# Order of the mean-square matmuls in the seven whole-width norms, and an early root on ScalarE

## The edit

On TensorE the matmuls on the seven-tile sum are issued for all token groups behind the first wait, and only those on the eighth square stay behind the second. The start flag is set once, on the first column, and the stop flag once, on the last. On ScalarE a root of one column (a constant, written to an unused place) is put behind the last square and ahead of the wait for the mean squares.

```diff
                 pe.wait_ge(summed, 7 * n + 7)
+                for c in range(nt // P):
+                    nc.tensor.matmul(ps[2][:, c:c + 1], NGS[n][:, 0, c * P:(c + 1) * P], onesm[:, 0:1], start=c == 0, stop=False)
                 pe.wait_ge(squared, 8 * n + 8)
                 for c in range(nt // P):
-                    nc.tensor.matmul(ps[2][:, c:c + 1], NGS[n][:, 0, c * P:(c + 1) * P], onesm[:, 0:1], start=True, stop=False)
                     last = nc.tensor.matmul(ps[2][:, c:c + 1], CGS[n][:, 1, c * P:(c + 1) * P], onesm[:, 0:1], start=False,
-                                            stop=True)
+                                            stop=c == nt // P - 1)
                 last.then_inc(ms_ready, 1)
...
             def root(n, nt):
+                act.activation(small[:, 3, 0:1], epsc[:, 0:1], ACT.Sqrt)
                 act.wait_ge(ms_ready, n + 1)
                 act.activation(rms[:, 0:nt // P], ps[2][:, 0:nt // P], ACT.Sqrt, bias=epsc[:, 0:1]).then_inc(rooted, 1)
```

## What the kernel has to compute

```python
def rms_norm(x, g):
    xf = x.astype(jnp.float32)
    y = xf * lax.rsqrt(jnp.mean(xf * xf, axis=-1, keepdims=True) + EPS)
    return (y * g.astype(jnp.float32)).astype(x.dtype)
```

## Baseline

| | before |
|---|---|
| median of 3 runs | 3096.39 us (3095.36 to 3100.27) |
| profiled execution, its own time | 3092.11 us |
| its span | 3090.2 us |
| TensorE busy | 2909.1 us (94%) |
| ScalarE busy | 936.5 us (30%) |
| mean granted TensorE clock | 0.975 |
| chain that ended last, TensorE's share | 80% |

### One profiled run, no edit

How to read it: one execution, slowest core, us unless ns; L and a number is a source line. 1 busy time by engine, 2 the same in 40 slices (tenths; PEclk the granted TensorE clock), 3 DMA queues, 4 the chain that set the end, 5 groups by cost and what they waited for, 6 DMA issues and landing times.

```text
span 3090.2 us, 40562 instructions
## 1 busy us (share of the span) xinstructions
PE 2909.1 (94%) x16366; PEld 2150.5 (70%) x16366; DVE 958.3 (31%) x1409; ACT 936.5 (30%) x1591; POOL 828.2 (27%) x644
## 2 busy tenths in 40 slices
PE   6999889998999999989988989999989899999998
PEld 4887668887888888868767768888744744444443
DVE  2505550123111111160543123212487323232334
ACT  3226441123221122232643233222464211111131
POOL 3323223334222322442313444444410200000011
PEclk9999999998999999999999999999999899999999
DMA  5124321111111221212422222232220479999940
GB/s 206 56 71 162 111 89 62 61 62 43 67 59 56 69 68 51 78 41 79 149 83 68 89 95 82 83 103 94 88 87 27 198 286 403 409 401 409 401 189 27
DMA packets 62184, 406.48 MB, mean 132 GB/s; under 512 B 7233, under 2 KB 8657, under 8 KB 18161
## 3 DMA queue, kind: packets, MB, share of 16 engines
q1 hardware_dynamic: 57600, 393.77, 34.3%
q0 software_dynamic: 1872, 6.72, 0.6%
q10 hardware_dynamic: 2592, 4.30, 0.4%
HBM read 402.66 MB, written 2.10 MB: 131 GB/s over the span
## 4 chain that ended last, share of the span: by engine, by line
PE 80%; issue 8%; DVE 4%; ACT 4%; POOL 3%; ACTq 0%; DMA 0%; POOLq 0%; DVEq 0%
PE ps L585 45%; PE ps L1025 7%; PE ps L1048 4%; PE ps L752 3%; POOL half_slots L1617 3%; PE ps L779 3%; PE ps L733 3%; PE ps L1067 2%; PE ps L1095 2%; PE ps L991 2%; PE ps L621 2%; PE ps L594 1%; PE ps L912 1%; PE ps L610 1%; DVE expert_parts L2336 1%
## 5 line engine op out<-in xcount | busy, mean ns | idle before, releaser
L585 PE MATMUL ps<-h_parts,half_slots 128*128 128x512 f32 (+1 forms) x5952 | 1164.7, 357 | 38.2 <-POOL half_slots L1617 14.5
L585 PEld LDWEIGHTS ps<-h_parts,half_slots 128*128 128x128 f32 x5952 | 983.9, 190 | 219.1 <-issue 31.2
L1617 POOL TENSOR_TENSOR half_slots<-ring,half_slots 128x1024 fp32r<-128x1024 f32 (+3 forms) x280 | 599.8, 2143 | 1082.3 <-ACT half_slots L1162 1081.9
L1162 ACT ACTIVATE half_slots<-ring 128x1024 fp32r<-128x1024 f32 (+3 forms) x280 | 267.5, 956 | 1269.3 <-PE ps L585 1258.3
L585 PE MATMUL ps<-hidden_parts,half_slots 128*128 128x512 f32 (+1 forms) x1584 | 305.1, 355 | 0.0
L585 PEld LDWEIGHTS ps<-hidden_parts,half_slots 128*128 128x128 f32 x1584 | 261.0, 188 | 43.6
L585 PE MATMUL ps<-y_parts,half_slots 128*128 128x512 f32 (+1 forms) x1152 | 228.5, 358 | 9.9 <-DVE y_parts L1938 9.7
L1025 PE MATMUL ps<-second_block,scratch 128*64 128x512 f32 x1024 | 223.3, 594 | 1.3 <-ACT scratch L1547 0.9
L585 PEld LDWEIGHTS ps<-y_parts,half_slots 128*128 128x128 f32 x1152 | 192.2, 191 | 44.1 <-issue 11.7
L1025 PEld LDWEIGHTS ps<-second_block,scratch 128*64 128x64 f32 x1024 | 74.6, 137 | 142.7 <-issue 142.7
L1991 DVE TENSOR_TENSOR first_block<-ps,first_block 128x768 f32<-128x768 f32 (+1 forms) x44 | 36.3, 824 | 434.0 <-PE ps L585 434.0
(11 more groups left out here) (312 smaller groups left out, 2983.5 us busy)
## 6 DMA issues: line engine op xcount, KB each, us to landing
second_block<-experts SPq DMA_DIRECT2D x192, 1024.0 KB, 9.0
ring<-stream SPq DMA_DIRECT2D x146, 1024.0 KB, 4.8
ring<-stream SPq DMA_DIRECT2D x16, 768.0 KB, 4.2
ring<-stream SPq DMA_DIRECT2D x16, 640.0 KB, 3.9
ring<-stream SPq DMA_DIRECT2D x16, 512.0 KB, 3.7
first_block<-bias POOLq DMA_DIRECT2D x16, 384.0 KB, 4.4
second_block<-w_gate SPq DMA_DIRECT2D x4, 1024.0 KB, 7.8
X<-xT ACTq DMA_DIRECT2D x8, 256.0 KB, 9.2
```

The lines of the kernel that those rows point to most:

```text
L585: last = nc.tensor.matmul(ps[s % 2][:, a:b], part(x, s)[:, k, :], parts[y][:, tile + k, a:b], start=start and k == 0 and n == 0, stop=stop ...
L1162: act.activation(part(0, s), raw_half(s), ACT.Copy).then_inc(hi_done, 1)
L1617: nc.gpsimd.tensor_tensor(part(1, s), raw_half(s), part(0, s).bitcast(fp32), ALU.subtract)\
```

## A guess before measuring

The prediction took the norm's serial chain (last square, mean-square matmuls, root, diagonal, spread) as the bound where the change acts; 9.7 - 1.3 - 0.8 - 0.3 = 7.3 us saved, 7 us passed on, gave 3089.4 us, range 3085 to 3096 us.

## Measured

The kernel needs nearly the same time, 0.33% less.

| | before | after |
|---|---|---|
| median | 3096.7 us (3092.43 to 3100.27, 11 runs) | 3087.95 us (3086.33 to 3089.51, 11 runs) |
| ratio, 95% interval | | 0.9967 (0.9960 to 0.9975) |
| profiled execution, its own time | 3092.11 us | 3086.72 us |
| its span | 3090.2 us | 3084.8 us |
| mean granted clock of it | 0.975 | 0.975 |

The medians lie 8.75 us apart, the two profiled executions 5.4 us. The one of before was among its fastest: the 11 runs of it reach up to 3100.27.

What follows compares the result with a forecast made beforehand.

Steps and rivals of the forecast that it cites:

- the early root saves nothing: ScalarE's root ahead of the mean-square wait: no gain by its table, whose 1.28 us load already stands behind the last square.
- the gain is bounded by ScalarE's idle time ahead of the roots: Wait for the mean-square matmuls in six norms: 11.4 us is the most the change can take away.
- keeps its share: Norm 0 keeps 1.73 us of idle time, as TensorE comes late with twelve matmuls to do; 9.7 us left elsewhere.
- the early root takes back 0.26 us in each of five norms: Norms 1, 2, 3, 4 and 6: the early root itself costs 1.3 us, as ScalarE becomes the later engine.
- adds 0.27 in norm 5: Norm 5, where the root follows the table load with no idle time: the early root adds 0.27 us.
- in norm 1 TensorE stays the later engine by 0.8 us: Norm 1: clock falls to 1.2 GHz at 732 us, so six remaining matmuls end near 733.8, ScalarE free near 733.1.
- The sum, 7.3 us: Saving over the norms: 9.7 - 1.3 - 0.8 - 0.3 = 7.3 us.
- nearly all of it passes to the end: Work behind each norm waits for it, so 7 us of the saving reaches the kernel's time, giving 3089.4 us.
- The strongest way to end slower: Small matmuls in TensorE's idle stretch keep its clock low longer: 2.25 us in six norms, 13.5 us, 3103 us; slower 0.07.

## Review

### Why the prediction was right, and which terms were off

The main cause of the measured gain, 8.75 us between the medians (3096.7 to 3087.95, ratio 0.9967, 0.9960 to 0.9975), is that the matmuls on the seven-tile sum left the path from last square to root. The last square is ScalarE's eighth square of a norm; the root follows it, and in between stood all mean-square matmuls, 12 or 8 of them, of which half now run, in norms 1 to 4 and 6, while TensorE waits for that square anyway. With that part of the change alone, and no early root, the kernel took 3087.51 us beside 3099.14 for the kernel before, ratio 0.9959 (0.9944 to 0.9973). When the changed kernel issued the matmuls on the seven-tile sum twice ahead of the wait for the last square, it still stayed below the kernel before (3092.39 us, ratio 0.9982); when the kernel before issued them twice behind that wait, it took 3111.99 us, 12.85 us more. So the place of these matmuls counts, and not their number alone.

- That the early root saves nothing, because the table load already stood right behind the last square: shown. The early root alone, with the matmuls in their old order, gave 3098.73 us, ratio 0.9999 (0.9990 to 1.0008). (In norm 5 the load stands behind two later instructions of ScalarE, with 0.02 us between as well.) The Trainium skill (ScalarE: Activation LUTs, "What ACT_TABLE_LOAD costs") has a table load of about 1283 ns and 1380 ns of draining beside it. The traces agree on the load, 1283 ns in all seven places; of the second part they show no sign, as 0.02 us lie between square and load and the root starts 1.29 us after the load's start where nothing else holds it. The measured 1.29 us is what counts here.
- That the gain is bounded by ScalarE's idle time ahead of the roots, 11.4 us, and that norm 0, where TensorE comes late and has no wait to use, keeps its share: right. The idle time fell to 3.4 us, of which norm 0 has 1.68. Its interval from table load to root even grew by 0.17 us, which the sum had at nothing.
- That the early root takes back 0.26 us in each of five norms, 1.3 us in all, and adds 0.27 in norm 5: mis-sized. It costs 0.11 to 0.12 us (1.40 to 1.41 us from load to root with it, 1.29 to 1.30 without), as the next root starts before it has ended. I had taken the duration of a root for the step between two. And it costs that only where ScalarE is later than TensorE, which was so in norms 3 to 6: about 0.5 us in all instead of 1.6.
- That in norm 1 TensorE stays the later engine by 0.8 us (its own end times, 733.8 and 733.1 us, give 0.7), because the clock falls to 1.2 GHz at 732 us, and in no other of norms 1 to 6: half right. Norm 1 saved 5.08 - 2.55 = 2.53 us, close to what the sum had for it (3.80 us of idle time, less 0.26 and 0.8, is 2.7). But norm 2 lost to the clock too: 3.88 - 2.14 = 1.74 us saved instead of 2.60 - 0.26 = 2.3. Its last six matmuls ran from 1304.4 to 1306.5 us, and from 1305.0 to 1306.5 the granted clock was 0.56 in the mean. Without the early root these six took 1.79 us instead of 2.06, and the root came 1.86 us after the load. In norm 3 the clock fell as well (0.76 in the mean of 1840.4 to 1841.7 us), but there ScalarE was the later engine and hid it.
- The sum, 7.3 us: 6.9 us in the traces (20.4 - 13.5 us over the seven norms). That it came so close is in part luck: the early root was put too high by 1.1 us and the loss to TensorE in norms 0, 1 and 2 too low by 1.5, so that the two errors nearly cancelled.
- That nearly all of it passes to the end, 7 us, so 3089.4 us: the median moved by 8.75 us to 3087.95, and the interval of that difference, 7.7 to 12.4 us, lies just above what the traces account for. The trace of before was a favourable execution (granted clock 0.975). It alone ran the eighth norm's matmuls at the full clock, worth 1.58 us, and it ran nearly all of norm 4's (2.18 us), which with the early root alone, the same matmuls, took 2.95 us. By the runs, too, the rest goes with the clock: three executions of the kernel before at 0.975 took 3092.1 to 3093.1 us and four of the changed kernel at 0.975 took 3086.3 to 3086.7, about 6 us apart, but 17 of 21 runs of the kernel before had 0.973 or less, and all 11 of the changed kernel 0.974 or more. A part of that is the change itself, which took matmuls at the half clock away; how much is not shown, and so the missing 1.9 us stay open.
- The strongest way to end slower, small matmuls in the idle stretch holding the clock low for longer behind each norm (3103 us): it did not happen. The mean granted clock of the profiled execution is 0.975 before and after, and with twice as many small matmuls in those stretches it was still 0.975. A smaller effect of that kind is not excluded: with the matmuls on the seven-tile sum issued twice, ahead of the wait or behind it, the unchanged stretch from the root of norm 0 to the table load of norm 1 took 686.5 and 685.7 us, in the four other kernels 683.0 to 683.7, in one trace of each.

The start flag was given once and not per column, with groups on several columns open at a time. The Trainium skill (PSUM — Partial Sum Buffer, "The four PSUM rules") has it that a second first-of-group matmul in the same bank makes the open group's next matmul overwrite instead of add, and that one such flag, on the first matmul issued there, with the groups in columns of their own, is one way out. No run here tried the other form.

### What to carry to other kernels

Where an engine idles on the last of several inputs, issue the work on the inputs that are ready ahead of that wait; the gain is read from the consumer's idle time, and ends where the consumer's other input (here a table load of 1.28 us on ScalarE) becomes the later one. Look in the trace for where a table load stands before hiding it by hand: here it was already out of the way, and the extra call brought nothing. Price an extra small instruction by the step from its start to the next one's, not by its duration.

### What the runs showed of the hardware that was not expected

The time of one and the same kernel goes with its mean granted clock. Of the 21 runs of the kernel before that were timed beside the variants, the two at 0.975 took 3092.56 and 3093.05 us, the two at 0.974 took 3095.07 and 3095.32, and the one at 0.970 took 3104.01 us. Part of this is when the clock falls in a short idle stretch of TensorE: behind the same 3.6 us of idle time, the eighth norm's matmuls ran at 2.4 GHz in the trace of the kernel before and at 1.2 GHz in that of the changed kernel, whose lines there are the same, worth 1.58 us. The Trainium skill (TensorE: Matmul & The Clock Gate, "What's actually happening") says that the number of matmuls at the low clock varies from run to run of one kernel. The runs agree as far as they can show it, with a granted clock of 0.970 to 0.975 over 21 runs of one kernel; the traces, one of each kernel, do not count it. A difference of a few us in a kernel of this kind is thus to be read from medians of many runs, and from local intervals, not from two spans.
